# Low and high activations of 256 tokens in one 512-column product, from the branch projections to the end

**Profile.** How to read it: one execution, slowest core, us unless ns; L and a number is a source line. 1 busy time by engine, 2 the same in 40 slices (tenths; PEclk the granted TensorE clock), 3 DMA queues, 4 the chain that set the end, 5 groups by cost and what they waited for, 6 DMA issues and landing times.

```text
span 1002.3 us, 23390 instructions
## 1 busy us (share of the span) xinstructions
PE 970.5 (97%) x10189; PEld 939.4 (94%) x10189; DVE 487.8 (49%) x878; ACT 365.0 (36%) x628; POOL 18.6 (2%) x29
## 2 busy tenths in 40 slices
PE   5989999999999999999999999999999999999996
PEld 5889888998999998999999999999999999999996
DVE  3569645532246356266435854444444444324242
ACT  6578345523324442563232232322222332121222
POOL 0100000000010000000000000000000000000000
PEclk9999999999999999999999999999999999999998
DMA  9822334414343535323533222222233322322312
GB/s 331 251 63 63 87 94 113 114 45 108 85 124 104 139 113 149 90 79 106 165 105 105 86 85 85 84 84 84 84 85 91 94 85 80 93 82 79 95 37 90
DMA packets 181103, 103.64 MB, mean 103 GB/s; under 512 B 4530, under 2 KB 179320, under 8 KB 180892
## 3 DMA queue, kind: packets, MB, share of 16 engines
q1 hardware_dynamic: 179484, 96.01, 34.0%
q0 software_dynamic: 912, 4.17, 1.2%
q10 hardware_dynamic: 624, 2.23, 0.6%
HBM read 99.07 MB, written 3.31 MB: 102 GB/s over the span
## 4 chain that ended last, share of the span: by engine, by line
PE 91%; DVE 3%; ACT 3%; issue 2%; DMA 0%; ACTq 0%; DVEq 0%
PE G L1764 76%; PE R L1772 12%; PE R L1775 2%; PE G L1809 1%; DVE w_lo L1280 1%; ACT w_hi L954 0%; DMA xtok<-in_x_prompt 0%; DVE cy L1442 0%; DVE cy L1441 0%; ACT L931 0%; DVE relT L1488 0%; ACT L970 0%; ACT inp L970 0%; ACT rn L982 0%; DVE cy L1438 0%
## 5 line engine op out<-in xcount | busy, mean ns | idle before, releaser
L1764 PE MATMUL G<-h_hi,w_hi 128*128 128x272 f32 (+1 forms) x1456 | 431.1, 296 | 4.6 <-DVE w_lo L1280 3.3
L1764 PE MATMUL G<-h_lo,w_hi 128*128 128x272 f32 (+1 forms) x1456 | 421.3, 289 | 0.0
L1764 PE MATMUL G<-h_hi,w_lo 128*128 128x272 f32 (+1 forms) x1456 | 420.8, 289 | 0.0
L1764 PEld LDWEIGHTS G<-h_hi,w_hi 128*128 128x128 f32 x1456 | 275.5, 189 | 8.7 <-issue 4.4
L1764 PEld LDWEIGHTS G<-h_lo,w_hi 128*128 128x128 f32 x1456 | 275.8, 189 | 0.0
L1764 PEld LDWEIGHTS G<-h_hi,w_lo 128*128 128x128 f32 x1456 | 275.5, 189 | 0.0
L1280 DVE TENSOR_TENSOR w_lo<-raw,w_hi 128x1024 fp32r<-128x1024 f32 (+2 forms) x138 | 158.4, 1148 | 223.2 <-ACT w_hi L954 222.8
L954 ACT ACTIVATE w_hi<-raw 128x1024 fp32r<-128x1024 f32 (+2 forms) x138 | 136.3, 988 | 98.7 <-PE G L1764 89.7
L1764 PE MATMUL G<-a_hi,w_hi 128*128 128x272 f32 (+2 forms) x340 | 98.5, 290 | 0.4 <-DVE w_lo L1280 0.4
L1764 PE MATMUL G<-a_hi,w_lo 128*128 128x272 f32 (+2 forms) x340 | 98.2, 289 | 0.0
L1764 PE MATMUL G<-a_lo,w_hi 128*128 128x272 f32 (+2 forms) x340 | 98.0, 288 | 0.0
(11 more groups left out here) (277 smaller groups left out, 1163.8 us busy)
## 6 DMA issues: line engine op xcount, KB each, us to landing
raw<-in_w_in SPq DMA_DIRECT2D x48, 512.0 KB, 5.2
raw<-in_w_up SPq DMA_DIRECT2D x44, 512.0 KB, 3.8
raw<-in_w_ada SPq DMA_DIRECT2D x32, 512.0 KB, 4.8
wada<-in_w_ada SPq DMA_DIRECT2D x8, 1024.0 KB, 11.2
raw<-in_w_down SPq DMA_DIRECT2D x16, 512.0 KB, 3.7
raw<-in_w_out SPq DMA_DIRECT2D x8, 512.0 KB, 3.7
raw<-in_w_down SPq DMA_DIRECT2D x8, 384.0 KB, 3.3
xT<-in_x_t POOLq DMA_DIRECT2D x1, 2176.0 KB, 9.8
```

The lines of the kernel that those rows point to most:

```text
L1764: ins = pe.matmul(out, w, x, start=(job.first and k == 0 and p == 0), stop=(job.last and k == job.nk - 1 and p == 2))
```

**Old kernel.**

- time, median of 3 runs: 1006.21 us (1003.43 to 1006.83)
- the profiled execution's own time: 1004.13 us
- its span: 1002.3 us
- TensorE busy: 970.5 us (97%)
- VectorE busy: 487.8 us (49%)
- ScalarE busy: 365.0 us (36%)
- chain that ended last: PE 91%, DVE 3%, ACT 3%, issue 2%
- stage of pa and pb (449.8 to 536.2 us): TensorE 85.75 of 86.40 us, VectorE 42.14 us
- stage of out (536.2 to 590 us): TensorE 53.80 of 53.80 us, VectorE 40.97 us
- stage of ffg and ffu (595 to 854 us): TensorE 258.80 of 259.00 us, VectorE 119.20 us
- stage of down, up to 987 us: TensorE 132.28 of 133.00 us, VectorE 49.12 us

**Reference program.**

```python
proj = h @ w_in                                    # 1024 -> 6152; then two recurrences
y_a = o_hg.reshape(B, T, HG_V) @ w_pa              # 512 -> 1024     "pa"
y_b = o_gdn.reshape(B, T, GDN_V) @ w_pb            # 512 -> 1024     "pb"
y = sigmoid(gate_a) * y_a + sigmoid(gate_b) * y_b
x = x + g1 * (y @ w_out)                           # 1024 -> 1024    "out"
h = rmsnorm(x, norm_ffn) * (1.0 + sc2) + sh2
gate, up = split(h @ w_up, 2)                      # 1024 -> 2816 each  "ffg", "ffu"
x = x + g2 * ((silu(gate) * up) @ w_down)          # 2816 -> 1024    "down"
return rmsnorm(x, final_norm), ...                 # and the new states
```

**Patch.** In the groups pb, pa, out, ffg, ffu and down the first half is now 256 tokens. For each k, one product takes the high weights over 512 columns, the low x of 256 tokens and then their high x, and fills a whole bank; the low weights times high x of the 256 tokens (256 columns) are added to the bank's first 256 columns. The second half, 288 tokens (290 for ffg and ffu), keeps its three passes. At evacuation ScalarE copies the bank's first 256 columns to SBUF, and VectorE adds that copy to the last 256 in place; then the reader goes on as before, over one contiguous row of tokens. All other groups of the input projection keep three passes for each half, with halves of 256 and 288 tokens. The high and low buffers of an activation are now one tensor with a constant distance between the parts.

```diff
-HALF = TOK // 2
+EDGE = 2 * P
+MERGED = ("pa", "pb", "out", "ffg", "ffu", "down")
...
+        def pairs(both, apart):
+            return lambda k: both[:, k:k + apart + 1:apart, 0:EDGE]
+
+        low_high = dict(o=pairs(o_both, 2 * NH), y=pairs(y_both, 28), h2=pairs(h_both, KD), a=pairs(a_both, KF))
+        merged = [g for g, x in enumerate(groups) if x[0] in MERGED]
+
+        def part_of(g):
+
+            return sq[:, 1, g % 2 * EDGE:(g % 2 + 1) * EDGE]
...
         def slot_view(g):
 
-            return G[:, g % 2, :, 0:HALF]
+            return slot_cols(g % 2, 0, TOK)
+
+        def slot_cols(s, c0, c1):
+
+            return G[:, s, :, :].rearrange("p b c -> p (b c)")[:, EDGE + c0:EDGE + c1]
...
+            def copy_part(g):
+
+                if g == ending:
+                    act.wait_ge(half_done, 1)
+                else:
+                    wait_group(act, g, walk)
+                if merged.index(g) >= 2:
+                    act.wait_ge(slot_whole, walk.plus(merged.index(g) - 1, 4))
+                act.activation(part_of(g), G[:, g % 2, 0, 0:EDGE], ACT.Copy).then_inc(part_copied, 1)
...
                 elif name == "evac":
                     g = a[0]
                     kind, arg, _ = groups[g]
+                    if kind in MERGED and g != ending:
+                        copy_part(g)
...
+            def join_slot(g):
+
+                whole = slot_cols(g % 2, 0, EDGE)
+                dve.wait_ge(part_copied, walk.plus(merged.index(g) + 1, 4))
+                dve.tensor_tensor(whole, whole, part_of(g), ALU.add).then_inc(slot_whole, 1)
+                dve.wait_ge(slot_whole, walk.plus(merged.index(g) + 1, 4))
...
                     elif kind in ("pa", "pb"):
                         wait_group(dve, g)
+                        join_slot(g)
...
                     elif g != ending and kind in ("out", "down"):
                         wait_group(dve, g)
+                        join_slot(g)
...
-                        for grp, half, inside, cols_ in PIECES:
-                            ins = dve.scalar_tensor_tensor(xT[:, arg, cols_], G[:, s, half, inside],
+                        for grp, cols_ in enumerate(GROUPS):
+                            ins = dve.scalar_tensor_tensor(xT[:, arg, cols_], slot_cols(s, cols_.start, cols_.stop),
...
                         wait_group(dve, g, walk)
-                        dve.tensor_tensor(halves(g_act[:, arg % 2, :]), slot_view(g), halves(mean_rn), ALU.mult)
...
+                        join_slot(g)
+                        dve.tensor_tensor(g_act[:, arg % 2, :], slot_view(g), mean_rn, ALU.mult)
...
                     elif kind == "ffu":
                         wait_group(dve, g, walk)
+                        join_slot(g)
...
-                        edge = SPLIT if job.group == ending else HALF
-                        cols_ = slice(edge, TOK + 2 if job.src == "h2" else TOK) if half else slice(0, edge)
-                        out = G[0:job.m, job.group % 2, half, 0:cols_.stop - cols_.start]
+                        cols_ = slice(EDGE, TOK + 2 if job.src == "h2" else TOK) if half else slice(0, EDGE)
+                        bank = G[0:job.m, job.group % 2, half, :]
+                        out = bank[:, 0:cols_.stop - EDGE] if half else bank[:, 512 - EDGE:512]
...
-                        for p, (w, x) in enumerate(((wh, xh), (wh, xl), (wl, xh))):
-                            ins = pe.matmul(out, w, x, start=(job.first and k == 0 and p == 0),
-                                            stop=(job.last and k == job.nk - 1 and p == 2))
+                        if half or groups[job.group][0] not in MERGED:
+                            passes = [(out, wh, xh), (out, wh, xl), (out, wl, xh)]
+                        else:
+                            passes = [(bank.rearrange("p (x t) -> p x t", x=2), wh, low_high[job.src](job.k0 + k)),
+                                      (bank[:, 0:EDGE], wl, xh)]
+                        for p, (to, w, x) in enumerate(passes):
+                            ins = pe.matmul(to, w, x, start=(job.first and k == 0 and p == 0),
+                                            stop=(job.last and k == job.nk - 1 and p == len(passes) - 1))
```

More of the change, by code:

```diff
@@ L471, in build @@
         h_at = (nc.sbuf_base + 31) // 32 * 32
-        h_hi = sb("h_hi", [P, KD, ROW], F32R)
-        h_lo = sb("h_lo", [P, KD, ROW], F32R)
+        h_both = sb("h_both", [P, 2 * KD, ROW], F32R)
+        h_lo, h_hi = h_both[:, 0:KD, :], h_both[:, KD:2 * KD, :]
         rn_at = (nc.sbuf_base + 31) // 32 * 32
@@ L556, in build @@
         where["mix"] += 2 * KD * row
-        o_hi = at("mix", "o_hi", [P, 2 * NH, TOK], F32R)
-        o_lo = at("mix", "o_lo", [P, 2 * NH, TOK], F32R)
+        o_both = at("mix", "o_both", [P, 4 * NH, TOK], F32R)
+        o_lo, o_hi = o_both[:, 0:2 * NH, :], o_both[:, 2 * NH:4 * NH, :]
         gate = at("mix", "gate", [P, 2, TOK])
@@ L561, in build @@
         assert where["mix"] == base + 36 * row
-        y_hi = at("mix", "y_hi", [P, KD, TOK], F32R)
-        y_lo = at("mix", "y_lo", [P, KD, TOK], F32R, off=base + KD * row)
+        y_both = at("mix", "y_both", [P, 36, TOK], F32R, off=base + KD * row)
+        y_lo, y_hi = y_both[:, 0:KD, :], y_both[:, 28:36, :]
         where["ffn"] += (KD + 2) * row
-        a_hi = at("ffn", "a_hi", [P, KF, TOK], F32R)
-        a_lo = at("ffn", "a_lo", [P, KF, TOK], F32R)
+        a_both = at("ffn", "a_both", [P, 2 * KF, TOK], F32R)
+        a_lo, a_hi = a_both[:, 0:KF, :], a_both[:, KF:2 * KF, :]
         g_act = at("ffn", "g_act", [P, 2, TOK], off=base + KD * row)
@@ L596, in build @@
         w_in = [sem(f"w_in{n}") for n in range(RAW)]
+        part_copied = sem("part_copied")
+        slot_whole = sem("slot_whole")
         w_hi_done = sem("w_hi_done")
@@ L678, in slot_view @@
         def slot_view(g):
-            return G[:, g % 2, :, 0:HALF]
-        def halves(ap):
-            return ap.rearrange("p (n t) -> p n t", n=2)
+            return slot_cols(g % 2, 0, TOK)
+        def slot_cols(s, c0, c1):
+            return G[:, s, :, :].rearrange("p b c -> p (b c)")[:, EDGE + c0:EDGE + c1]
         def wait_bank(eng, n):
@@ L698, in wait_group @@
             eng.wait_ge(job_done, walk.plus(done, 4) if walk else done)
-        PIECES = [(0, 0, slice(0, HALF), slice(0, HALF)),
-                  (0, 1, slice(0, SEQ - HALF), slice(HALF, SEQ)),
-                  (1, 1, slice(SEQ - HALF, HALF), slice(SEQ, TOK))]
         GROUPS = [slice(0, SEQ), slice(SEQ, TOK)]
@@ L708, in build @@
         Y_ORDER = [("dve", 0), ("act", 1), ("dve", 2), ("act", 3), ("dve", N_CHUNK)]
-        SPLIT = 2 * P
         TAIL = [range(0, 2), range(2, CHUNKS)]
-        LAST = [(0, slice(0, SPLIT), [slice(0, SPLIT)]),
-                (1, slice(0, TOK - SPLIT), [slice(SPLIT, SEQ), slice(SEQ, TOK)])]
+        LAST = [(0, slice(0, EDGE), [slice(0, EDGE)]),
+                (1, slice(0, TOK - EDGE), [slice(EDGE, SEQ), slice(SEQ, TOK)])]
         head_norms = {n: sum(dict(onorm=1, g_norm=1).get(x[0], 0) for x in plan[:n]) for n in range(len(plan))}
@@ L1133, in _ @@
                                       (ytok[0:DEC, N_CHUNK, cols_], lambda b: R[0:DEC, b, 0:P])])
+                elif name == "last" and a[0] == 0:
+                    copy_part(ending)
                 elif name == "tail":
@@ L1167, in _ @@
                     kind, arg, _ = groups[g]
+                    if kind in MERGED and g != ending:
+                        copy_part(g)
                     if kind == "gagb":
                         wait_group(act, g)
-                        act.activation(halves(acc[0:QUAD + NH, :]), G[0:QUAD + NH, g % 2, :, 0:HALF], ACT.Copy)\
+                        act.activation(acc[0:QUAD + NH, :], slot_view(g)[0:QUAD + NH], ACT.Copy)\
                             .then_inc(slot_user["act"], 1)
@@ L1185, in _ @@
                         s = g % 2
-                        act.activation(ext[:, 3:3 + HALF], G[:, s, 0, 0:HALF], ACT.Copy)
-                        act.activation(ext[:, 3 + HALF:3 + SEQ], G[:, s, 1, 0:SEQ - HALF], ACT.Copy)
-                        act.activation(ext[:, SEQ + 6:EXT], G[:, s, 1, SEQ - HALF:HALF], ACT.Copy)\
+                        act.activation(ext[:, 3:3 + SEQ], slot_cols(s, 0, SEQ), ACT.Copy)
+                        act.activation(ext[:, SEQ + 6:EXT], slot_cols(s, SEQ, TOK), ACT.Copy)\
                             .then_inc(slot_user["act"], 1)
@@ L1198, in _ @@
                         dst = inp[:, pair, h, :]
-                        act.activation(halves(dst), slot_view(g), ACT.Copy,
+                        act.activation(dst, slot_view(g), ACT.Copy,
                                        scale=QSCALE if kind == "hq" else 1.0).then_inc(slot_user["act"], 1)
@@ L1204, in _ @@
                         loaded[0] = "sigmoid"
-                        act.activation(halves(inp[:, pair, 4 + h, :]), slot_view(g), ACT.Sigmoid)
```

(31 more changed lines are left out.)

**After the run.** Run time went up by 0.63%.

| | before | after |
|---|---|---|
| time, median of 8 runs | 1006.52 us (1003.43 to 1007.2) | 1012.19 us (1010.06 to 1015.24) |
| ratio | | 1.0063, 95% interval 1.0052 to 1.0074 |
| the profiled execution's own time | 1004.13 us | 1011.91 us |
| its span | 1002.3 us | 1010.1 us |

The change made the kernel slower by 0.6%. One of the ten executions of the kernel with pa and pb left as before, reported further down, took 2397.35 us and is left out of its ratio. From the page of the kernel after: the span, the busy time of each engine, and the two new groups of part 5, the copy (L991) and the add (L1336).

A forecast was written before the change was run, and what follows sets the result against it. From the branch projections on, TensorE's product pitches were taken to set the time: 1006.2 - 6.6 us saved + 3.4 us lost (pa 2.6, paired first ffg and ffu 0.8) = 1003.0 us, range 998 to 1009 us.

The forecast's parts named there:

- TensorE never rests from the projections on: From the branch projections to the end, TensorE never rests, so the time there is the sum of its product pitches.
- One product less per k saves 10 ns: Five products for six in 656 k's of the merged groups: 10 ns saved each, 6.6 us in all.
- a fixed cost of 12 to 13 ns per product: Reading of TensorE's pitches where the time above the columns at 2.4 GHz is fixed: 8 us saved over 656 products.
- a line through the distances at 256 and 288 columns: Other reading of TensorE's pitches, through 119 and 133 ns: 5 to 10 ns a product, 3 to 7 us saved.
- Copy, add and handovers take 0.9 us: Added to each evacuation in series: ScalarE copy 0.36 us, VectorE add 0.42 us, with handovers 0.9 us.
- In ffu the low weights come 5.8 us after the group's end: At ffu boundaries, 4.9 us plus 0.9 more gives 5.8, against the next job's 6.0: it just fits.
- Pa doesn't fit: After pa, low weights come at 3.65 us where TensorE wants them at 3.0: about 0.65 us, four times, 2.6 us.
- The first ffg and ffu, which run side by side and fill both slots at once, lose 0.8 us: At the paired first ffg and ffu, whose slots are wanted at once, about 0.8 us are lost.
- Out and down fit likewise: In out and down the lengthened evacuation also fits, as in ffu; no loss counted.
- The way to the other side: Copy, add, handovers take 1.4 us; 22 ffu evacuations overrun 0.3 us each, saving only 4: near 1012 us. Slower: chance 0.21.

**Why the prediction was wrong.**

The main cause: ScalarE's copy and VectorE's add of 256 columns were put in series between the end of a group and the low weights of the job after next, which lengthened that chain (by 1.05 us in ffu), past the length of a job, and cost TensorE about 11 us in waits and slower restarts, more than the 4.3 us that the products saved. With only that evacuation added to the old three passes the kernel took 1015.87 us against 1006.71; with the new products and no copy and add it took 1001.28; with both but the copy and add made while the second half was computed, 1002.73.

The prediction was 1003.0 us, 998 to 1009, faster; measured were 1012.19 us against 1006.52, slower. Point by point:

- *TensorE never rests from the projections on, so distances between products set the time.* Right. With the copy and add left out, shorter products were worth 4.3 us in the trace and 5.4 us between the medians.
- *One product less per k saves 10 ns, 6.6 us in all.* Right in sign, too large: 6.6 ns and 4.3 us in the trace without copy and add. The prediction weighed a fixed cost of 12 to 13 ns per product against a line through the distances at 256 and 288 columns, which leaves 5 to 10 ns. A 512-column product takes 231 ns, 18 ns above its columns at 2.4 GHz where 256 columns have 12: the distance grows faster than the columns, the line was the better reading, and 10 ns, between the two, was generous. The line through 119 and 133 ns is 7 ns plus 0.4375 ns a column; it gives 231 ns at 512 columns, and 7 ns would be 4.6 us over 656 products. By the Trainium skill (TensorE: Matmul & The Clock Gate, section "Back-to-back issue gap") the isolated distance is the columns at 2.4 GHz plus 2.5 ns, 216 ns for 512 columns, and a stream of weight loads and products sustains 131 ns; here, with a weight load before every product, the trace has 231, and the measurement decides.
- *Copy, add and handovers take 0.9 us.* Mis-sized: 1.05 in ffu. The copy took 0.38 us and the add 0.43, against 0.36 and 0.42 estimated; the handovers took more.
- *In ffu the low weights come 5.8 us after the group's end, within a job of 6.0: it just fits.* This is the step that failed outright. They come 6.08 us after the next job's start, and a job is 6.02 us long. Besides the 0.15 us of the chain, the prediction counted 4.9 us from VectorE's first step, 0.19 us after TensorE had begun the next job; from that start, which is where a job's length begins, they were 5.03 before the change. Less than 0.3 us turned a fit into a wait at the start of 18 of the 22 ffu jobs. The waits themselves are only 0.12 and 0.03 us in turn, but the first product after each takes 0.34 us to the next instead of 0.23. Together with the boundaries' smaller delays that is 3.6 us, where the prediction had nothing.
- *Pa doesn't fit: the low weights come 1.5 us later than now, TensorE waits 0.65 us, four times, 2.6 us.* The mechanism and the place were right: they came 1.52 us later (3.81 us after the next job's start instead of 2.29). Each of the four waits grew by 0.97 us, as TensorE had begun the next job 0.15 us before the moment from which the prediction counted and takes weights up 0.15 us after they are ready. Three later boundaries of this stage, about 0.4 us each with the restart, were not forecast. Together 5.0 us instead of 2.6. With pa and pb left as they were, the kernel took 1008.10 us against 1006.71, about 4 us less than the change.
- *The first ffg and ffu, which run side by side and fill both slots at once, lose 0.8 us.* 1.4 us: 0.9 until the first slot is free, and 0.5 at the job after the pair, as ffu's copy stands behind ScalarE's silu, which waits for ffg's evacuation.
- *Out and down fit likewise.* Right but for one wait of 0.9 us, for values of the seventh down group that TensorE transposes.
- The way to the other side that it named, each ffu evacuation overrunning by 0.3 us for 1012 us, was the right kind: they cost 0.19 us each on average, and pa, pb and the pair made up the difference.

So the saving was 4.3 us instead of 6.6, and the waits with their restarts 10.9 instead of 3.4. That makes 6.6 us slower, near the 6.8 us by which the two traces differ without the stretch at half clock in the later one (1.5 us); the medians differ by 5.7 us. Whether the executions behind the medians have such a stretch isn't known.

**What to carry to other kernels.**

When a change shortens the work of a saturated engine and lengthens the chain behind it, compare the new chain with the slack at each kind of boundary, counted from the start of the product that hides it and not from the first step that the other engine shows, and treat a fit within 0.2 us as a miss. Work added to an evacuation should wait for the part that it reads, not for the whole group: the same copies and adds that made this kernel 0.6% slower left it 0.3% faster than before when they ran beside the second half. On an engine that goes through its steps in order, a step that waits also holds back what stands behind it: a split, or the copy for the next group.

**What the runs showed of the hardware.**

- The distance between float32r products, each with its weight load, is not columns at 2.4 GHz plus a constant but lies on a line of 7 ns plus 0.4375 ns a column: 119 ns at 256, 133 at 288 and 231 at 512 columns, which is 12, 13 and 18 ns above the columns at 2.4 GHz.
- A wait of TensorE has a price beyond itself: the first product after one takes about 0.1 us longer to the next (0.34 instead of 0.23 us in ffu, 0.31 in pa and pb), and this follows a wait of 0.03 us as well as one of 1.27.
- Copy and add on one bank, while TensorE filled the other bank of the same slot, did not change the distances between products there: medians of 134 ns at 290 and 133 at 288 columns with them and without.
